# One layer of an attention and expert kernel on eight cores: rows of h replicated by copies and transpositions, masks loaded as bytes, first weights in contiguous halves

## The chip, the cores and the metric

The kernel runs as one program on the 8 cores of a Trainium2 chip. Each core computes 32 of the 256 tokens, and the cores do not talk to each other; each reads its own copy of all weights from memory. The metric is the device time in microseconds (us) of the slowest core. An undone step on one core does not count unless that core is, or becomes, the slowest.

## What is computed

The reference is one layer of a decoder trunk, for 256 tokens of width 1024, in float32:

```python
h_n = rmsnorm(h, norm_mix_g[l]);  proj = h_n @ w_in[l]           # q, k, v of two groups of 8 heads
o_a = dilated_window_attention(qa, ka, va)                       # masks "taps" / "untapped"
o_b = stick_breaking_attention(qb, kb, vb)                       # masks "earlier" / "later"
h = h + concat([rmsnorm(o_a, ...), rmsnorm(o_b, ...)]) @ w_out[l]
h = h + memory_cross_attention(rmsnorm(h, ...), rmsnorm(mem, ...), ...)
x_n = rmsnorm(h, norm_ffn_g[l])
h = h + peer_ffn(x_n, w_q_peer[l], peer_sub_keys[l], peer_u[l], peer_v[l])
```

`peer_ffn` scores 128 + 128 keys per head (8 heads), takes the 16 best of each, the 16 best sums of those, and so 16 experts per token and head. It reads one row of `u` and one of `v` for each expert, takes the dot product of the token's `x_n` with the `u` row, a gelu and a softmax weight, and adds up the `v` rows so weighed.

## The kernel before, in words

**Two streams of data.** The queue of SyncE (SP) loads x, the gains, 32 weight blocks of 1 MB (in the order of the table `ORDER`), the memory rows, the masks and the keys. The blocks go into a ring of 8 slots: block n waits until block n-8 was used (`w_used`). The first block is loaded as two halves, so that TensorE can begin with the first one. GpSimd's queue (POOL) then issues the gathers: 32 columns of experts, each a gather of 128 rows of 8 KB (the u and v rows of one expert lie side by side), at most 4 of them in flight; the last 4 columns are gathered as 8 halves.

**Order of the work.** It is written out by hand for each engine, with semaphores between them: projections of K_B, Q_B, K_A, Q_A; the two attentions; OUT0/OUT1; memory attention (V_MEM, O_MEM); then `project_pair(PEER0)`, `peer_scores(0)`, and on VectorE (DVE) `choose(0)`, which finds the experts of the first half of the heads. The first gather starts as soon as the first expert's number is there. `PEER2`, `peer_scores(1)` and `choose(1)` do the same for the second half while gathers run.

**Replicated h.** The 32 tokens of a core are needed four times over, on 128 partitions (4 groups of 2 heads each). Before, SP loads x of the 32 tokens four times into `h`; after `peer_scores(0)` TensorE adds together the joined outputs with `row_of` (4 matmuls of 256 columns), DVE adds them to `h` after `choose(0)` (`add_to_h`), ScalarE (ACT) takes the sum of squares, and DVE writes `x_rep = h * root * gain_row` with `gain_row`, the ffn gain loaded on all partitions. Then come the dot products of the first 4 columns (`dot_group(0)`), and the scale and weights of them.

**Masks.** `const` holds the float32 masks and a counter `iota_cand`, 1238 floats per partition. `gain` holds the gains and other columns, 309 floats per partition, with `sum_parts` (same-token matrix) among them. TensorE waits for `const` ahead of the `later` matmuls (L619), DVE ahead of L1215.

Lines of the profile that matter: L366 weight loads, L379 loads of h, L843 the rounded copy of a weight block by ACT (the first one of it on K_A's first block is the one spoken of below), L431 and L438 the gathers, L455 the projection of K_A, L712 the matmuls of V_MEM, L776 the sum of v rows, L867 `take_pair`, L762 the `row_of` matmuls.

## Time and profile before

| what | us |
|---|---|
| median of 3 runs (lowest, highest) | 231.02 (230.53, 231.3) |
| the profiled execution's own time | 231.65 |
| its span, first to last instruction, slowest core (core 5) | 229.8 |
| spans of cores 0 to 7 | 226.0, 227.8, 229.6, 225.4, 227.0, 229.8, 227.9, 229.4 |

A span is what the trace covers; 1.8 us of the execution lie outside it. Start times in the trace are counted from the core's first instruction. The profile names, for each instruction, how long its engine was idle ahead of it and what ended that; a wait for several semaphores is put down to the last one.

### The profile page before, as it was taken

The numbers are of one execution on the slowest core, as the hardware profiler recorded it, in microseconds if no ns is written. First come the engines' busy times: TensorE is split into PE (matmuls) and PEld (weight loads), VectorE is DVE, ScalarE is ACT, GpSimd is POOL, SyncE is SP. The second block draws the span as 40 slices with busy tenths as digits, with TensorE's granted clock in tenths as the row PEclk, the third lists the DMA queues.
The fourth block names the chain that finished last, engine by engine and source line by source line (L and its number), as shares of the span: only waits on it lengthen the run. The fifth ranks groups of instructions, "written<-read, shape, count | busy, mean of one in ns | idle before, by whom it ended". The sixth has DMA issues, their size and how long they took to land.

```text
span 229.8 us, 3892 instructions; the slowest of 8 cores (225.4 to 229.8 us)
## 1 busy us (share of the span) xinstructions
PE 142.5 (62%) x1520; PEld 101.1 (44%) x1520; DVE 128.1 (56%) x430; ACT 66.6 (29%) x167; POOL 45.8 (20%) x52
## 2 busy tenths in 40 slices
PE   5979999999889995999885125004432305060633
PEld 4869889887666873696452012002111101020200
DVE  0189884498365626321267678989524354444730
ACT  2781498737736541201022452020000000000000
POOL 3100000000000000000024144324334344457400
PEclk9999999999999999599999655555555756655575
DMA  5999999999999999999987999999999999999970
GB/s 143 273 346 336 326 328 350 351 332 344 318 269 386 338 334 329 345 344 301 346 295 238 285 309 338 336 346 351 339 345 332 354 342 345 344 346 322 278 302 26
DMA packets 11474, 72.48 MB, mean 315 GB/s; under 512 B 1344, under 2 KB 1600, under 8 KB 3776
## 3 DMA queue, kind: packets, MB, share of 16 engines
q1 hardware_dynamic: 6176, 38.61, 50.6%
q0 software_dynamic: 5184, 33.56, 43.2%
q8 instruction: 12, 0.20, 0.3%
q10 hardware_dynamic: 96, 0.07, 0.1%
q14 instruction: 6, 0.05, 0.1%
HBM read 72.10 MB, written 0.13 MB: 314 GB/s over the span
## 4 chain that ended last, share of the span: by engine, by line
DMA 34%; PE 25%; DVE 22%; ACT 8%; issue 5%; SPq 2%; POOL 1%; POOLq 1%; DVEq 0%; ACTq 0%
DMA room<-uv_rows,expert_i 20%; DMA room<-weights 9%; DMA room<-uv_rows,halved_i 5%; PE ps L455 5%; DVE room L1419 4%; PE ps L466 4%; PE ps L574 3%; DVE junk L1366 3%; ACT w_hi L843 2%; PE ps L544 2%; PE ps L702 2%; PE ps L776 1%; POOL room L438 1%; PE ps L551 1%; DVE ring_lo L1083 1%
## 5 line engine op out<-in xcount | busy, mean ns | idle before, releaser
L776 PE MATMUL ps<-room,k_memt 128*32 128x256 f32 x256 | 29.5, 627 | 63.6 <-DVE k_memt L1429 58.7
L1419 DVE SCALAR_TENSOR_TENSOR room<-room,mem_rows 128x1024 f32<-128x1024 f32 x32 | 38.6, 1223 | 29.6 <-DMA room<-uv_rows,expert_i 27.3
L776 PEld LDWEIGHTS ps<-room,k_memt 128*32 128x32 f32 x256 | 10.5, 163 | 82.1 <-DVE k_memt L1429 65.1
L431 POOL DMA_INDIRECT room<-uv_rows,expert_i x28 | 32.5, 1160 | 50.2 <-DMA room<-uv_rows,expert_i 36.0
L1030 ACT ACTIVATE acts<-dots 128x4 f32<-128x4 f32 (+1 forms) x9 | 1.8, 205 | 70.5 <-DVE room L1419 70.5
L341 POOL TENSOR_TENSOR stage<-stage 128x4 f32<-128x4 f32 x1 | 0.2, 201 | 108.0 <-DVE stage L1349 108.0
L1083 DVE TENSOR_TENSOR ring_lo<-room,w_hi 128x2048 fp32r<-128x2048 f32 x6 | 13.7, 2289 | 8.5 <-ACT w_hi L843 8.4
L466 PE MATMUL ps<-stage,x_rows 128*128 128x256 f32 x64 | 14.8, 384 | 1.2 <-ACT room L822 1.2
L544 PE MATMUL ps<-room,turned 128*32 128x256 f32 x192 | 12.5, 382 | 2.6 <-DMA room<-weights 1.7
L466 PEld LDWEIGHTS ps<-stage,x_rows 128*128 128x128 f32 x64 | 11.9, 190 | 3.9 <-ACT room L822 2.0
L574 PE MATMUL ps<-ident 128*128 128x128 f32 x74 | 12.3, 328 | 1.7 <-POOL ident L401 1.7
L574 PEld LDWEIGHTS ps<-ident 128*128 128x128 f32 x74 | 11.5, 241 | 2.5 <-POOL ident L401 1.7
L438 POOL DMA_INDIRECT room<-uv_rows,halved_i x8 | 10.1, 1268 | 3.9 <-PE ps L776 1.8
L843 ACT ACTIVATE w_hi<-room 128x2048 fp32r<-128x2048 f32 x5 | 9.6, 1913 | 3.6 <-DMA room<-weights 3.6
L1089 DVE SCALAR_TENSOR_TENSOR x_lo<-ps,gain,x_hi 128x128 fp32r<-128x128 f32 x16 | 4.4, 340 | 10.4 <-ACT x_hi L848 10.4
L544 PEld LDWEIGHTS ps<-room,turned 128*32 128x32 f32 x192 | 6.0, 109 | 7.9 <-issue 4.4
L822 ACT ACTIVATE room<-ps,gain 128x256 f32<-128x256 f32 x16 | 6.6, 468 | 4.6 <-PE ps L466 4.6
L526 PE MATMUL ps<-room,turned 128*32 128x128 f32 x192 | 6.9, 299 | 0.6 <-DVE turned L1285 0.6
L551 PE MATMUL ps<-ident,parts_sb 128*128 128x128 f32 x9 | 2.8, 352 | 7.0 <-ACT parts_sb L867 5.8
L1366 DVE SCALAR_TENSOR_TENSOR junk<-const,stage 128x54 f32<-128x54 f32 (+1 forms) x31 | 6.2, 253 | 0.1
L526 PEld LDWEIGHTS ps<-room,turned 128*32 128x32 f32 x192 | 5.6, 119 | 1.4 <-DVE turned L1285 0.8
L514 PE MATMUL ps<-x_hi,w_hi 128*128 128x256 f32 x32 | 4.5, 288 | 1.7 <-DVE w_hi L1134 1.3
(210 smaller groups left out, 252.0 us busy)
## 6 DMA issues: line engine op xcount, KB each, us to landing
room<-weights SPq DMA_DIRECT2D x31, 1024.0 KB, 16.3
x_rows<-x SPq DMA_DIRECT2D x2, 512.0 KB, 6.0
room<-weights SPq DMA_DIRECT2D x2, 512.0 KB, 10.2
mem_rows<-mem SPq DMA_DIRECT2D x1, 1024.0 KB, 24.4
stage<-keys SPq DMA_DIRECT2D x1, 1024.0 KB, 14.1
const<-consts SPq DMA_DIRECT2D x1, 619.0 KB, 26.5
normed<-x SPq DMA_DIRECT2D x4, 128.0 KB, 9.8
gain_row<-ffn_gain_row SPq DMA_DIRECT2D x1, 512.0 KB, 12.8
```

Of the source, the lines that this page charges most:

```text
L431: pool.indirect_dma_start(out=place, out_offset=None, in_=uv_rows, in_offset=bass.IndirectOffsetOnAxis(ap=expert_i[:, j // TOPK, j % TOPK: ...
L438: pool.indirect_dma_start(out=place[:, w * D:(w + 1) * D], out_offset=None, in_=halves, in_offset=bass.IndirectOffsetOnAxis(ap=halved_i[:, ...
L455: ins = pe.matmul(bank(b + t), x_[:, 4 * a + k, t * P:(t + 1) * P], w[:, k, :], start=(a == 0 and k == 0 and m == 0), stop=(a == 1 and k = ...
L466: ins = pe.matmul(ps[:, b, k % 2 * SEQ:][:, 0:SEQ], x_rows[:, s, k * P:(k + 1) * P], weighed[s], start=(s == 0), stop=(s == 1))
L526: ins = pe.matmul(ps[c * OWN:(c + 1) * OWN, b, 0:P], turned[:, 4 * a + k, :], raw_of(n)[:, k, c * P:(c + 1) * P], start=(first and k == 0) ...
L544: ins = pe.matmul(ps[c * OWN:(c + 1) * OWN, b, 0:2 * P].rearrange("p (u n) -> p u n", u=2), turned[:, 4 * a + k, :], both[:, :, k, c * P:( ...
L574: pe.matmul(ps[:, b, 0:P], ident[:], ident[:], start=True, stop=True)
L776: ins = pe.matmul(ps[q * OWN:(q + 1) * OWN, 5, 0:FQ], spread[:, j, :], gathered[j % GSLOTS][:, D + q * FQ:][:, 0:FQ], start=(j == 0), stop ...
L843: act.activation(hi_of(n), raw_of(n), ACT.Copy).then_inc(w_hi_ready, 1)
L1083: dve.tensor_tensor(lo_of(n), raw_of(n), hi_of(n).bitcast(F32), ALU.subtract).then_inc(w_lo_ready, 1)
L1366: step.on(dve.scalar_tensor_tensor(match[:, k, 0:n], iota_cand[:, 0:n], best_at[:, half, k:k + 1], cand_id[:, half, 0:n], ALU.is_equal, AL ...
L1419: dve.scalar_tensor_tensor(row, row, 1.0, x_rep, ALU.mult, ALU.mult, accum_out=dots[:, j:j + 1]).then_inc(dots_done, 1)
```

## The change

- `x_rep` and h on 128 partitions come from what is already on the chip. ACT copies `turned` (h times the ffn gain, one column block of 32 tokens for each 128 features) and `mixed` (h) four times side by side (`gained_four`, `h_four`), TensorE transposes each with 8 transpositions into PSUM (`turn_four`), ACT copies the first one to `x_rep` and takes the squares from the second. The root of the mean is no longer in `x_rep`; it is the scale of the gelu. The four loads of h, the load of `gain_row`, `row_of`, `add_to_h` and the multiplication into `x_rep` go. The wait of SP on `mem_rooted`, ahead of the h loads, goes too.
- The masks are loaded as bytes (1024 bytes per partition in place of 4952), and POOL widens them into `const` with 6 instructions. `not_earlier` and `untapped` are computed from `earlier` and `taps`. The same-token matrix is made by POOL with 4 `affine_select`, so the gains' load shrinks from 309 to 192 floats per partition.
- The first weight block lies in memory as two contiguous halves; each partition still gets a row of 4 KB per half, but the rows of a half follow each other.

```diff
             sp.dma_start(gain[:], cols).then_inc(loaded_small, 16)
-            sp.dma_start(ring[0][:, 0:FIRST], weights[0][:, 0:FIRST]).then_inc(first_loaded, 16)
-            sp.dma_start(ring[0][:, FIRST:], weights[0][:, FIRST:]).then_inc(w_loaded[0], 16)
+            first_parts = weights[0].rearrange("(a r) (b n) -> a (r b) n", a=2, b=2)
+            sp.dma_start(ring[0][:, 0:FIRST], first_parts[0]).then_inc(first_loaded, 16)
+            sp.dma_start(ring[0][:, FIRST:], first_parts[1]).then_inc(w_loaded[0], 16)
...
-            sp.dma_start(const[:], consts).then_inc(loaded_const, 16)
-            load_weights(PLACE[Q_A, 0], PLACE[OUT0, 0])
-            sp.wait_ge(mem_rooted, NT)
-            for r in range(REP):
-                sp.dma_start(h[r * OWN:(r + 1) * OWN, :], x[0:OWN]).then_inc(h_loaded, 16)
-            sp.dma_start(gain_row[:], ffn_gain_row.partition_broadcast(P)).then_inc(gain_loaded, 16)
-            load_weights(PLACE[OUT0, 0], PLACE[Q_MEM, 0])
+            sp.dma_start(flag_bytes[:], flags).then_inc(loaded_const, 16)
+            load_weights(PLACE[Q_A, 0], PLACE[Q_MEM, 0])
...
+            pool.wait_ge(loaded_const, 16)
+            pool.tensor_scalar(constant("later"), flag("later"), -1.0, None, ALU.mult).then_inc(flags_widened, 1)
+            pool.tensor_copy(constant("earlier"), flag("earlier")).then_inc(flags_widened, 1)
...
-            pe.wait_ge(row_of_ready, QUADS)
-            for n in range(2):
-                for c in range(2):
-                    ins = pe.matmul(ps[:, 4 + n, c * 2 * P:(c + 1) * 2 * P], row_of[:, 2 * n + c, :],
-                                    out_parts.rearrange("p n c -> p (n c)"), start=True, stop=True)
-                ins.then_inc(out_joined, 1)
+            turn_four(1, gained_four, 5, rep_turned)
+            turn_four(2, h_four, 2, h_rows_turned)
...
+            act.wait_ge(turned_ready, 4)
+            for src, four in ((turned, gained_four), (mixed, h_four)):
+                act.activation(four.rearrange("p (k r t) -> p k r t", k=KD, r=REP),
+                               src.unsqueeze(2).broadcast_to([P, KD, REP, OWN]), ACT.Copy).then_inc(four_ready, 1)
             take_pair(PEER0)
...
-            dve.wait_ge(loaded_const, 16)
+            dve.wait_ge(flags_widened, 6)
...
-            add_to_h()
             dve.wait_ge(h_rooted, 2)
             shifted_means(15, 1, P)
             newton(15, 1, P, h_scaled)
-            dve.wait_ge(gain_loaded, 16)
-            dve.wait_ge(h_scaled, 2)
-            chain(dve.scalar_tensor_tensor(x_rep, h, root_of[:, 15:16], gain_row[:], ALU.mult, ALU.mult))
-            finish_gates(0)
+            dve.wait_ge(rep_ready, 1)
             for m in range(BETWEEN):
                 dot_group(m)
+                if m == 0:
+                    finish_gates(0)
```

On ACT, between the memory attention's last copy (`own_mem`) and the second list of candidates (L1010 before, L1034 after), this stands before:

```order
L985 ACTIVATE own_mem<-ps 128x128 [waits m_out]
L867 ACTIVATE parts_sb<-ps 128x256 [waits w_used]
L991 ACTIVATE stage<-ps 128x128 [waits qp_turned] x2
L1010 ACTIVATE stage<-stage 128x8 [waits ids_ready]
L1010 ACTIVATE stage<-stage 128x4 x2
L1010 ACTIVATE stage<-stage 128x8 [waits ids_ready]
```

and this after:

```order
L1005 ACTIVATE own_mem<-ps 128x128 [waits m_out]
L1017 ACTIVATE x_rows<-turned 128x1024 [waits turned_ready]
L1017 ACTIVATE normed<-x_rows 128x1024
L887 ACTIVATE parts_sb<-ps 128x256 [waits w_used]
L1011 ACTIVATE stage<-ps 128x128 [waits qp_turned] x2
L1034 ACTIVATE stage<-stage 128x8 [waits ids_ready]
L1034 ACTIVATE stage<-stage 128x4 x2
L1038 ACTIVATE mem_rows<-ps 128x1024 [waits rep_turned]
L818 ACTIVATE normed,mean_of<-ps 128x1024 [waits h_rows_turned]
```

Two copies of 1024 elements came in ahead of `take_pair(PEER0)` (L867, after L887), and the copy to `x_rep` and the squares now stand ahead of the second list of candidates, where before the squares stood behind it.

On POOL, from the end of its set-up to the first gather, this stands before:

```order
L405 MEMSET row_of 128x512
L409 COPY row_of<-gain 32x128 [waits loaded_small,pool_step]
L409 COPY row_of<-gain 32x128 x3
L341 TENSOR_TENSOR stage<-stage 128x4 [waits ids_ready,row_of_ready]
L431 DMA room<-uv_rows,expert_i 128x2048 [waits experts_ready] x3
```

and this after:

```order
L406 MEMSET sum_parts 128x128
L409 AFFINE_SELECT sum_parts<-sum_parts 128x128 [waits pool_step] x4
L419 TENSOR_SCALAR const<-flag_bytes 128x512 [waits loaded_const]
L420 CAST const<-flag_bytes 128x64
L421 TENSOR_SCALAR const<-flag_bytes 128x64
L423 CAST const<-flag_bytes 128x256
L424 TENSOR_SCALAR const<-flag_bytes 128x256
L426 CAST const<-flag_bytes 128x54
L345 TENSOR_TENSOR stage<-stage 128x4 [waits ids_ready]
L447 DMA room<-uv_rows,expert_i 128x2048 [waits experts_ready] x3
```

POOL now widens 1206 elements per partition after the masks have landed; the gathers stand in the same order behind.

On SP's queue, from the memory rows to the keys, this stands before:

```order
L374 DMA mem_rows<-mem 128x2x1024
L375 DMA const<-consts 128x1238
L366 DMA room<-weights 128x2048 x2
L366 DMA room<-weights 128x2048 [waits w_used] x8
L379 DMA normed<-x 32x1024 [waits mem_rooted]
L379 DMA normed<-x 32x1024 x3
L380 DMA gain_row<-ffn_gain_row 128x1024
L366 DMA room<-weights 128x2048 [waits w_used] x2
L384 DMA stage<-keys 128x2048 [waits a_scores]
```

and this after:

```order
L380 DMA mem_rows<-mem 128x2x1024
L381 DMA flag_bytes<-flags 128x1024
L370 DMA room<-weights 128x2048 x2
L370 DMA room<-weights 128x2048 [waits w_used] x10
L385 DMA stage<-keys 128x2048 [waits a_scores]
```

Five loads and one wait went out from between the weight loads.

## Rows read from the trace of the kernel before

**Rows 1.** The page: DMA busy tenths, GB/s in 40 slices, the gathers' queue.

```profile
DMA  5999999999999999999987999999999999999970
GB/s 143 273 346 336 326 328 350 351 332 344 318 269 386 338 334 329 345 344 301 346 295 238 285 309 338 336 346 351 339 345 332 354 342 345 344 346 322 278 302 26
...
q0 software_dynamic: 5184, 33.56, 43.2%
```

**Rows 2.** Chain that ended last, core 5: start us, length us, what.

```profile
5.83 20.22 DMA room<-weights
26.07 1.92 ACT w_hi L843
...
160.15 11.90 DMA room<-uv_rows,expert_i
```

**Rows 3.** DMA issues: count, KB each, median us from issue to landing.

```profile
const<-consts SPq DMA_DIRECT2D x1, 619.0 KB, 26.5
normed<-x SPq DMA_DIRECT2D x4, 128.0 KB, 9.8
gain_row<-ffn_gain_row SPq DMA_DIRECT2D x1, 512.0 KB, 12.8
...
gain<-cols SPq DMA_DIRECT2D x1, 154.5 KB, 7.4
```

**Rows 4.** Stretches of core 5; last three columns: granted clock, DMA share, GB/s.

```profile
60.00:68.00 8.00, 7.40 (x170) 5.97 (x169) 2.73 (x6) 4.20 (x6) 0.00 (x0) 1.00 1.02 277
90.00:98.00 8.00, 6.71 (x58) 5.11 (x59) 2.86 (x13) 2.21 (x9) 0.00 (x0) 0.57 0.99 337
120.00:121.00 1.00, 0.44 (x9) 0.00 (x0) 0.94 (x11) 0.00 (x0) 0.73 (x2) 1.00 0.10 41
121.00:122.00 1.00, 0.00 (x0) 0.00 (x0) 0.96 (x7) 0.00 (x0) 0.73 (x2) 1.00 0.04 16
130.00:200.00 70.00, 19.86 (x178) 7.93 (x178) 43.79 (x153) 8.78 (x23) 26.30 (x22) 0.55 0.99 339
```

**Rows 5.** Stretches of core 7, same columns.

```profile
90.00:98.00 8.00, 6.46 (x99) 5.37 (x92) 3.62 (x17) 2.80 (x10) 0.00 (x0) 1.00 0.99 335
...
120.00:121.00 1.00, 0.55 (x12) 0.06 (x4) 0.93 (x7) 0.00 (x0) 0.91 (x1) 1.00 0.80 270
```

**Rows 6.** Timeline of POOL, first gather: core 5.

```profile
119.30 1.12 POOL L431 DMA_INDIRECT room<-uv_rows,expert_i  x1 [0.59 <-issue]
```

**Rows 7.** The same of core 7.

```profile
117.38 1.12 POOL L431 DMA_INDIRECT room<-uv_rows,expert_i  x1 [0.59 <-issue]
```

**Rows 8.** Timeline of core 5, 0 to 46 us, in order of time.

```profile
8.60 0.85 SPq L375 DMA_DIRECT2D const<-consts  x1
9.23 1.31 POOL L409 COPY row_of<-gain 32x128 f32<-32x128 f32 x4 [6.61 <-DMA gain<-cols]
12.09 0.69 DVE L1134 CAST w_hi<-room 128x1024 fp32r<-128x1024 f32 x1 [0.59 <-DMA room<-weights]
28.04 2.14 PE L455 MATMUL ps<-w_hi,x_hi 128*128 128x512 f32 x8 [0.42 <-ACT w_hi L843]
33.77 1.91 PE L567 MATMUL ps<-ident,mem_rows 128*128 128x128 f32 x16
39.48 0.69 DVE L1215 SCALAR_TENSOR_TENSOR stage<-ps,stage 128x512 f32<-128x512 f32 x1 [1.59 <-ACT stage L914]
42.79 1.89 PE L619 MATMUL ps<-stage,const 128*128 128x256 f32 x8
```

**Rows 9.** The same projection on core 2.

```profile
28.52 1.67 PE L455 MATMUL ps<-w_hi,x_hi 128*128 128x512 f32 x6 [1.37 <-ACT w_hi L843]
```

**Rows 10.** Timeline of core 5, 104 to 130 us.

```profile
105.24 4.55 SPq L366 DMA_DIRECT2D room<-weights  x4
...
111.17 0.29 DVE L1285 TENSOR_TENSOR turned<-x_rows,gain 128x128 f32<-128x128 f32 x1
114.71 0.38 ACT L867 ACTIVATE parts_sb<-ps 128x256 f32<-128x256 f32 x1 [7.53 <-PE ps L544]
...
116.58 1.99 PE L762 MATMUL ps<-normed,row_of 128*128 128x256 f32 x8
...
129.16 1.06 ACT L798 ACTIVATE normed<-normed 128x1024 f32<-128x1024 f32 x1 [4.39 <-DVE normed L1275]
```

More of the change, by code:

```diff
@@ L20 @@
 U32 = mybir.dt.uint32
+U8 = mybir.dt.uint8
 ALU = mybir.AluOpType
@@ L105 @@
 _at = 0
-for _name, _n in (("same_token", OWN), ("taps", SEQ),
-                  ("untapped", SEQ), ("earlier", NT * OWN), ("not_earlier", NT * OWN), ("later", NT * SEQ),
-                  ("iota_cand", NCAND)):
+for _name, _n in (("earlier", NT * OWN), ("later", NT * SEQ), ("taps", SEQ), ("iota_cand", NCAND),
+                  ("not_earlier", NT * OWN), ("untapped", SEQ)):
     CONST[_name] = slice(_at, _at + _n)
@@ L123, in on, with hybrid_layer @@
         return self.n
-def hybrid_layer(nc, x, mem, weights, keys, ffn_gain_row, cols, consts, uv_rows, out):
+def hybrid_layer(nc, x, mem, weights, keys, cols, flags, uv_rows, out):
     with ExitStack() as ctx:
@@ L740, in peer_queries, with turn_four @@
                     pe.wait_ge(qp_ready, n - 1)
-                turn_part(parts_sb[:, n % 2, :], (4, 3)[n % 2]).then_inc(qp_turned, 1)
+                turn_part(parts_sb[:, n % 2, :], (4, 7)[n % 2]).then_inc(qp_turned, 1)
+            def turn_four(n, src, b, done):
+                pe.wait_ge(four_ready, n)
+                for k in range(KD):
+                    ins = pe.transpose(ps[:, b + k // 4, (k % 4) * P:][:, 0:P], src[:, k * P:(k + 1) * P], ident[:])
+                ins.then_inc(done, 1)
             def peer_scores(half):
@@ L1011, in _ @@
                                        bias=top_id[:, 0, one[0], one[1]:one[1] + 1]).then_inc(cand_id_ready, 1)
-            act.wait_ge(h_ready, 2)
-            squares(h, 15, D, h_rooted, squared)
+                if not late:
+                    act.wait_ge(rep_turned, 1)
+                    act.activation(x_rep, bank(5, 2), ACT.Copy).then_inc(rep_ready, 1)
+                    act.wait_ge(h_rows_turned, 1)
+                    squares(bank(2, 2), 15, D, h_rooted, squared)
             take_pair(PEER2)
@@ L1018, in _ @@
                 rows = slice(q * OWN, (q + 1) * OWN)
[L1019 removed]
+                act.activation(h_quarters[rows, :], ps[rows, 2 + q // 2, q % 2 * FQ:][:, 0:FQ],
+                               ACT.Copy).then_inc(quartered, 1)
             def gates(half):
@@ L1029, in gelu @@
                 act.wait_ge(dots_done, last)
-                act.activation(acts[:, first:last], dots[:, first:last], ACT.Gelu).then_inc(gelu_done, 1)
+                act.activation(acts[:, first:last], dots[:, first:last], ACT.Gelu,
+                               scale=root_of[:, 15:16]).then_inc(gelu_done, 1)
             gates(0)
@@ L1269, in _ @@
                                      ALU.mult, ALU.add).then_inc(taken[OUT0], 1)
-            def add_to_h():
-                for n in range(2):
-                    dve.wait_ge(out_joined, n + 1)
-                    two = h.rearrange("p (n c j) -> p c n j", n=2, c=QUADS)[:, 2 * n:2 * n + 2]
-                    dve.tensor_tensor(two, two, ps[:, 4 + n, :].rearrange("p (c n j) -> p c n j", c=2, n=2),
-                                      ALU.add).then_inc(h_ready, 1)
             def gained(n, b, gains):
```

82 lines of the change are left out of this document (46 added, 36 removed).

## Prediction

> **What bounds the kernel now.** I read the page's slices of DMA first, then the chain that ended last, then stretches of single microseconds around the first gather, on several cores, and last the timeline of each engine where the change touches it.
>
> The DMA slices look like a kernel that is bound by its transfers: nine tenths or more nearly everywhere, 330 to 350 GB/s [rows 1]. The chain says otherwise for half of the time. It runs over a DMA until 26.07 (the load of K_A's first block), then over no DMA at all until 160.15 [rows 2]: TensorE, ACT and DVE hand the work to each other, and the weights lie ready. The gathers are the second half: 33.56 MB [rows 1], and from 130 to 200 us the DMA share is 0.99 at 339 GB/s [rows 4]. So the span is three pieces: a front bound by the first loads, a middle bound by computation that ends with the first gather (119.30 on core 5 [rows 6]), and gathers bound by bandwidth, which last the same however early the weights were in.
>
> What joins the pieces is the decisive place. The last weight blocks and the first gathers can overlap, and then bytes saved ahead are time saved. On core 5 they don't: between 120 and 122 us the DMA engines are almost idle, share 0.10 and 0.04 [rows 4]. The weights are all in and the first gather's rows have not begun. On core 7 they do: in the same microsecond its engines are at 0.80 [rows 5], and its first gather was issued at 117.38 [rows 7]. Core 7 gains 119.30 - 117.38 = 1.92 us on core 5 there and ends only 229.8 - 229.4 = 0.4 us earlier; so about 1.5 us of its time is the overlap. The head start of core 7 has a reason of its own: from 90 to 98 us core 5's granted clock is 0.57 (much of it at the lower level, 1.2 GHz) and core 7's is 1.00 (2.4 GHz) [rows 4, 5]. Nothing in the change touches that stretch.
>
> **The change part by part.**
>
> *Bytes.* The masks go from 128 x 4952 to 128 x 1024 bytes, 0.50 MB less; the gains from 128 x 1236 to 128 x 768, 0.06 MB less; the four loads of h and `gain_row` were 4 x 128 KB + 512 KB [rows 3], 1.05 MB. Together 1.61 MB, at 339 GB/s 4.75 us of all DMA engines. The h and gain loads also ran slowly: 60 to 68 us moved 277 GB/s [rows 4], 8 x (339 - 277) / 339 = 1.5 us more. So the weight stream could be up to 6.2 us ahead at its end.
>
> *How much of it is worth anything.* The last four weight blocks are issued from 105.24 on [rows 10], since they wait for V_MEM's matmuls to free slots, which is computation. Four blocks of 1.05 MB take 4.2 / 0.339 = 12.4 us, with about 2 us from issue to first byte (an estimate from the first gather: issued at 119.30, engines idle until 122 [rows 6, 4]) 105.2 + 2 + 12.4 = 119.6. Before, they were in at about 120 [rows 4]. So most of the saved time turns into idle engines ahead of 107 us, and on core 5 the gathers start when they start: this term is 0. On a core like 7 the overlap goes, 1.5 us.
>
> *The front.* K_A's first block has 0.06 MB less ahead of it: 0.2 us. The contiguous halves move as many bytes in rows of 4 KB as before; the trace has no such load of weights to compare, so I bound it: nothing if the order of addresses doesn't matter, and at most what DVE waited for the first half, 0.59 us [rows 8], since behind that stand DVE's own instructions. I take 0.3, in the middle. TensorE waited 0.42 us for K_A's block on core 5 and 1.37 on core 2 [rows 8, 9], so an earlier block is worth no more than that unless the projections before it also start earlier, which they do with the first half. Front: 0.5 us, bounds 0.0 and 1.4.
>
> *Two copies on ACT ahead of `take_pair(PEER0)`.* This is on the path to the first gather. A pass of 1024 elements (L798) takes 1.06 us [rows 10]; two take 2.1. They can start when `turned` is complete, 111.17 + 0.29 = 111.46, so they end near 113.6. ACT was idle for 7.53 us until 114.71 [rows 10]. Hidden, with 1.1 us to spare; without that cover they would cost 2.1.
>
> *Transpositions.* 8 of them take 1.91 us (each is two entries of the 16 [rows 8]), so 16 take 3.8 against 1.99 for the `row_of` matmuls [rows 10]: PEER2 starts 1.8 us later, at 120.4. It waits for its weights until about then anyway, and what comes of it (`choose(1)`) has all the gathers of the first half of the heads to hide behind. 0. If it weren't hidden: 1.8.
>
> *ACT's squares ahead of the second candidates.* The second transposition ends near 116.6 + 3.8 = 120.4; squares and two small steps, 1.06 + 0.2 + 0.5, end at 122.2. The candidates are for the experts 8 to 15, whose gathers come many microseconds later. 0.
>
> *DVE.* `add_to_h` and the pass to `x_rep` go (some 2.4 us), and the first dot products start earlier. From 130 on the gathers set the pace (share 0.99 [rows 4]) and DVE is busy 43.79 of 70 us there. 0.
>
> *Widening on POOL.* `const` lands at 8.60 + 26.5 = 35.1 us [rows 8, 3]; the bytes somewhat before. POOL then has 1206 elements. Nothing in the trace widens bytes. From above: the four copies of 128 elements take 1.31 us [rows 8], 2.6 ns per element with all overhead, 3.1 us; if reading bytes doubles that, 6.2. From below 0. I take 3.1: ready at 38.2. DVE needs them at 39.48, and TensorE's `later` matmuls, at 42.79, need DVE's two passes of 0.69: a delay of up to 42.79 - 39.48 - 1.4 = 1.9 us is still free. Hidden, up to 39.48 + 1.9 - 35.1 = 6.3 us of widening.
>
> *SP's wait for `mem_rooted`.* It only held weight loads that nobody waited for. 0.
>
> **The sum.** Core 5 type: -0.5. Core 7 type: -0.5 - 1.5 = -2.0. In the profiled execution core 5 stays the slowest, 229.8 - 0.5 = 229.3; core 7 would be at 227.4. The profiled execution (231.65) is 0.6 above the median (231.02), so in other executions the slow stretch of the clock falls elsewhere and the slowest core is sometimes of the other kind. For the median I take -1.0, between the two and nearer to the core that leads here: **230.0 us**. Own range 228.9 to 230.6.
>
> **The rivals.**
>
> *The bytes count in full.* If the gathers are in truth held by the weight stream on all cores, the time falls by 4.75 us to 226.3. For it: the DMA slices [rows 1]. Against it: the two idle microseconds [rows 4]. The Trainium skill ("SBUF — State Buffer", section "A bandwidth-pool intuition that's wrong") says that HBM is almost always the end-to-end bottleneck; by that rule the saved 1.61 MB would be saved time, 226.3. The trace agrees for the gathers and not for the middle. Chance 0.13.
>
> *The front gives more.* From 0 to 10 us the transfers run far below their later rate (143 in the first slice of 5.75 us and 273 in the next, against 346 [rows 1]). If the strided rows of the first half are the reason, the half lands 1 us or more earlier, TensorE starts earlier, and everything behind moves: -1.5 to -2.5 on core 5 too, 229.0. Against it: only 0.59 us of waiting for that half shows. Chance 0.15.
>
> *No change.* The front gives 0.2 or less, and the slowest core is nearly always one whose clock fell, with idle engines ahead of the gathers: 231.0 - 0.2 = 230.8. Chance 0.20.
>
> *Slower: the widening is late.* If POOL takes three times my figure, 9.4 us, `later` and `earlier` are 3.1 us late for TensorE at 42.79, and the whole middle moves: 231.0 + 3.1 - 0.5 = 233.6. It decides from 6.3 us on. For it: nothing in the trace has POOL read bytes. Against it: 3.1 is already from the costliest row. By the Trainium skill ("SBUF — State Buffer", section "Who interferes with whom") POOL and a DVE instruction with two SBUF inputs exclude each other; one such pass of DVE in its way would add about 2 us to 3.1, still inside 6.3. Chance 0.08.
>
> **How the numbers follow.** A difference under 0.3% (0.69 us) can hardly be told from none here. The likeliest case has 0.44; its own range crosses the 0.69 line, so I count 0.27 of it as faster and 0.17 as same. Faster 0.27 + 0.13 + 0.15 = 0.55; same 0.17 + 0.20 = 0.37; slower 0.08. The range leaves out the slower case and about half of the first rival: 227.2 to 231.4.
>
> **What would show it.** Right: on each core a stretch of idle DMA engines ahead of the first gather's rows, longer than before, and another near 105 us; the first gather about 0.5 us earlier than before at the same clock; from the first gather to the end 110.5 us on core 5's kind, and core 7's 112.0 fallen to the same; ACT still idle ahead of `take_pair(PEER0)`; the widening done before 39.5 us. Wrong: the first gather's time unmoved or later, with TensorE waiting for `later` or ACT's copies ending after 114.7; or gathers that take clearly less or more time than before from first to last, for which I have no term.

## The result, and the profile after

| | before | after |
|---|---|---|
| median of 33 runs each (lowest, highest), us | 231.0 (229.87, 232.21) | 229.95 (228.69, 231.96) |
| ratio (95% interval) | | 0.9956 (0.994 to 0.9973) |
| profiled execution, its own time | 231.65 | 229.8 |
| span of core 5, the slowest in both | 229.8 | 228.0 |
| mean of the 8 cores' spans | 227.9 | 226.0 |

The change makes the kernel 0.44% faster, 1.05 us. Both profiled executions have core 5 as the slowest, so its rows can be laid beside each other. Executions in which one die was disturbed are left out of the ratios here and below, and where the one profile of a kernel is of such an execution (`before_halves`, and cores 0 to 3 of `after_early`) only rows that it leaves untouched are used.

The page after has the same shape as before [rows 1]: the slices of DMA busy tenths and GB/s, then the two queues (packets, MB, share).

```profile
DMA  5999999999999999994988999999999999999970
GB/s 144 308 333 323 345 341 326 332 351 332 352 292 331 332 309 318 323 342 138 295 336 270 275 303 348 351 344 333 348 346 335 351 354 338 349 339 313 287 323 27
...
q1 hardware_dynamic: 5840, 37.00, 49.0%
q0 software_dynamic: 5184, 33.56, 43.4%
```

The gathers' 33.56 MB are what they were; the loads' queue now moves 37.00 MB. The second slice moves 308 GB/s where it moved 273, and one slice in the middle has fallen from 301 to 138: an idle stretch that was not there. This is the issue of the two halves (count, KB each, median us to landing); before it was 10.2 us.

```profile
room<-weights SPq DMA_DIRECT2D x2, 512.0 KB, 8.4
```

**Front.** The timeline of core 5 after, in order of time (start, length, engine, line; in brackets the engine's idle time ahead of it and what ended that):

```profile
10.64 0.68 DVE L1163 CAST w_hi<-room 128x1024 fp32r<-128x1024 f32 x1
25.07 1.91 ACT L863 ACTIVATE w_hi<-room 128x2048 fp32r<-128x2048 f32 x1 [2.19 <-DMA room<-weights]
27.04 2.11 PE L471 MATMUL ps<-w_hi,x_hi 128*128 128x512 f32 x8 [0.55 <-ACT w_hi L863]
30.36 2.28 DVE L1112 TENSOR_TENSOR ring_lo<-room,w_hi 128x2048 fp32r<-128x2048 f32 x1
31.59 2.41 POOL L419 TENSOR_SCALAR const<-flag_bytes 128x512 f32<-128x512 uint8 x1 [27.51 <-DMA flag_bytes<-flags]
...
34.78 0.40 POOL L423 CAST const<-flag_bytes 128x256 f32<-128x256 uint8 x1
35.26 1.07 POOL L424 TENSOR_SCALAR const<-flag_bytes 128x256 f32<-128x256 uint8 x1
36.39 0.23 POOL L426 CAST const<-flag_bytes 128x54 f32<-128x54 uint8 x1
38.44 0.69 DVE L1244 SCALAR_TENSOR_TENSOR stage<-ps,stage 128x512 f32<-128x512 f32 x1 [1.58 <-ACT stage L934]
41.74 1.89 PE L636 MATMUL ps<-stage,const 128*128 128x256 f32 x8
```

DVE's first rounded copy starts at 10.64 where it started at 12.09 after a wait of 0.59 [rows 8]; there is no wait now, and DVE's first instruction, which waits for ACT and, behind that, for the gains, starts at 9.60 in place of 10.37. ACT's copy of K_A's first block, still released by its load, starts at 25.07 (26.07 [rows 2]), TensorE's projection at 27.04 (28.04 [rows 8]), the `later` matmuls at 41.74 (42.79): the whole front is 1.0 us earlier. The widening takes 5.0 us and ends at 36.6, 1.8 us ahead of DVE. Its first instruction (L419) is long because it starts inside a pass of DVE that reads two operands from SBUF, the memory on the chip (L1112), and ends 1.36 us behind that pass. On core 7 it starts earlier in the pass and is longer by as much:

```profile
30.00 2.28 DVE L1112 TENSOR_TENSOR ring_lo<-room,w_hi 128x2048 fp32r<-128x2048 f32 x1
30.74 2.91 POOL L419 TENSOR_SCALAR const<-flag_bytes 128x512 f32<-128x512 uint8 x1 [26.66 <-DMA flag_bytes<-flags]
```

Where no such pass is in its way (core 3 of `after_again`, core 7 of `after_loads_2`) it takes 1.51 us.

**Middle.** The same core around the first gather:

```profile
110.47 1.06 ACT L1017 ACTIVATE x_rows<-turned 128x1024 f32<-128x1024 f32 x1 [4.31 <-DVE turned L1307]
111.43 1.04 ACT L1017 ACTIVATE normed<-x_rows 128x1024 f32<-128x1024 f32 x1
113.69 0.38 ACT L887 ACTIVATE parts_sb<-ps 128x256 f32<-128x256 f32 x1 [1.22 <-PE ps L561]
115.56 1.09 PE L764 MATMUL ps<-ident,x_rows 128*128 128x128 f32 x8
116.48 1.04 PE L764 MATMUL ps<-ident,normed 128*128 128x128 f32 x8
117.42 0.20 POOL L345 TENSOR_TENSOR stage<-stage 128x4 f32<-128x4 f32 x1 [80.79 <-DVE stage L1371]
117.79 1.17 POOL L447 DMA_INDIRECT room<-uv_rows,expert_i  x1 [0.17 <-issue]
121.47 1.53 PE L561 MATMUL ps<-room,turned 128*32 128x256 f32 x23 [2.08 <-DMA room<-weights]
```

And two rows of before that are needed beside them, POOL's instruction ahead of the first gather (L341 before, L345 after) and TensorE's wait for a block of PEER2:

```profile
118.51 0.20 POOL L341 TENSOR_TENSOR stage<-stage 128x4 f32<-128x4 f32 x1 [107.96 <-DVE stage L1349]
122.10 2.02 PE L544 MATMUL ps<-room,turned 128*32 128x256 f32 x26 [1.67 <-DMA room<-weights]
```

POOL's small sum comes 1.09 us earlier (118.51 to 117.42): the front's 1.0 and next to nothing more. The first gather comes 1.51 us earlier (119.30 [rows 6] to 117.79). The other 0.42 us are POOL's own: between its sum and the gather it was idle for 0.59 us [rows 6], and now for 0.17.

**The DMA engines of core 5** after (the last columns are granted clock, DMA share, GB/s), beside [rows 4]:

```profile
90.00:98.00 8.00, 7.45 (x67) 5.85 (x67) 2.37 (x12) 2.39 (x9) 0.00 (x0) 0.59 0.99 324
98.00:110.00 12.00, 10.81 (x160) 9.08 (x160) 3.10 (x8) 0.65 (x2) 0.00 (x0) 1.00 0.71 238
104.00:106.00 2.00, 1.51 (x44) 1.24 (x37) 0.00 (x0) 0.49 (x2) 0.00 (x0) 1.00 0.00 0
120.00:121.00 1.00, 0.00 (x0) 0.00 (x0) 0.96 (x7) 0.48 (x2) 0.73 (x2) 1.00 0.37 66
130.00:200.00 70.00, 18.64 (x168) 7.31 (x172) 41.79 (x149) 4.75 (x10) 28.77 (x23) 0.53 0.99 340
```

The clock between 90 and 98 us is the same (0.59 against 0.57). From 104 to 106 us nothing at all is transferred. From 98 to 110 us core 5's DMA engines were busy all the time before (share 0.97) and have a share of 0.71 now, 3.5 idle us in 12; that is where most of this core's saved bytes went. On core 7, whose clock was 1.00 in both, they were not lost in this way. These are its rows from before and after:

```profile
98.00:110.00 12.00, 10.81 (x168) 8.73 (x170) 3.09 (x8) 0.64 (x2) 0.00 (x0) 1.00 1.01 349
```

```profile
98.00:110.00 12.00, 10.81 (x185) 7.90 (x187) 2.88 (x7) 2.65 (x4) 0.00 (x0) 1.00 0.94 301
```

So it is on the other cores: after the change, the three whose granted clock stayed at 1.00 from 88 to 98 us (3, 6 and 7) are idle for 0.6 to 1.0 us between 98 and 112 us, the five where it fell (0.66 to 0.83) for 1.6 to 3.8; before, every core for under 0.9. A core whose clock falls turns most of the saved bytes into idle time in the middle; one whose clock stays up doesn't, though what it gains in the end is uneven: core 7's span fell by 3.7 us, core 3's, with 1.00 in both, grew by 1.5.

From the first gather to the end it is 228.0 - 117.79 = 110.2 us on core 5, against 110.5. On core 7 the first gather is at

```profile
114.82 1.17 POOL L447 DMA_INDIRECT room<-uv_rows,expert_i  x1 [0.17 <-issue]
```

and 225.7 - 114.82 = 110.9 us follow, against 229.4 - 117.38 = 112.0. One core's figure for this stretch says little: before it lies between 108.9 and 112.0 on the eight cores, after between 107.7 and 111.4, and on cores 2 and 3 it grew by 1.4 and 2.5 us.

Over the 8 cores, from the same rows of each: K_A's projection starts at 27.83 in the mean before and 26.58 after (-1.26 before rounding); from there to the first gather it is 89.84 and 89.42 (-0.42); from there to the end 110.19 and 109.97 (-0.22). The span falls by 1.9 in the mean. A mean over the cores isn't the metric, but it holds less of the luck of a single core. It is still one execution of each kernel; the medians of 33 differ by 1.05.

### The profile page after: what moved, and what is told of

It reads as the page before. It is cut to its first block, busy times and chain, and to the rows that moved or that the text cites. A ratio compares the mean times of both kernels' runs of the same rounds, so it can differ in the third digit from the quotient of the medians.

```text
span 228.0 us, 3911 instructions; the slowest of 8 cores (223.0 to 228.0 us)
## 1 busy us (share of the span) xinstructions
PE 141.7 (62%) x1528; PEld 102.0 (45%) x1528; DVE 125.4 (55%) x427; ACT 70.2 (31%) x170; POOL 51.8 (23%) x58
## 3 DMA queue, kind: packets, MB, share of 16 engines
q0 software_dynamic: 5184, 33.56, 43.4%
## 4 chain that ended last, share of the span: by engine, by line
DMA 45%; PE 25%; DVE 10%; issue 6%; ACT 6%; POOL 3%; SPq 2%; POOLq 1%; DVEq 0%; ACTq 0%
DMA room<-uv_rows,expert_i 32%; DMA room<-weights 8%; PE ps L471 5%; DMA room<-uv_rows,halved_i 5%; PE ps L482 4%; POOL room L454 3%; PE ps L591 3%; ACT w_hi L863 2%; PE ps L561 2%; PE ps L719 2%; SPq L370 1%; DVE ring_lo L1112 1%; PE ps L796 1%; PE ps L568 1%; PE ps L495 1%
## 5 line engine op out<-in xcount | busy, mean ns | idle before, releaser
L447 POOL DMA_INDIRECT room<-uv_rows,expert_i x28 | 33.7, 1203 | 48.0 <-DMA room<-uv_rows,expert_i 36.0
L1058 ACT ACTIVATE acts<-dots,root_of 128x4 f32<-128x4 f32 (+1 forms) x9 | 2.7, 297 | 74.7 <-DVE room L1441 74.7
L1112 DVE TENSOR_TENSOR ring_lo<-room,w_hi 128x2048 fp32r<-128x2048 f32 x6 | 13.7, 2289 | 9.0 <-ACT w_hi L863 8.9
L345 POOL TENSOR_TENSOR stage<-stage 128x4 f32<-128x4 f32 x1 | 0.2, 198 | 80.8 <-DVE stage L1371 80.8
L591 PE MATMUL ps<-ident 128*128 128x128 f32 x74 | 12.9, 338 | 1.7 <-POOL ident L402 1.7
L561 PE MATMUL ps<-room,turned 128*32 128x256 f32 x192 | 11.8, 381 | 3.0 <-DMA room<-weights 2.1
L591 PEld LDWEIGHTS ps<-ident 128*128 128x128 f32 x74 | 12.2, 253 | 2.5 <-POOL ident L402 1.7
L1118 DVE SCALAR_TENSOR_TENSOR x_lo<-ps,gain,x_hi 128x128 fp32r<-128x128 f32 x16 | 4.4, 341 | 9.6 <-ACT x_hi L868 9.6
L419 POOL TENSOR_SCALAR const<-flag_bytes 128x512 f32<-128x512 uint8 x1 | 2.4, 2412 | 27.5 <-DMA flag_bytes<-flags 27.5
L1118 DVE SCALAR_TENSOR_TENSOR m_lo<-ps,gain,m_hi 128x128 fp32r<-128x128 f32 x16 | 4.3, 342 | 2.1 <-ACT m_hi L868 2.1
```

What stands on the lines that cost most here:

```text
L447: pool.indirect_dma_start(out=place, out_offset=None, in_=uv_rows, in_offset=bass.IndirectOffsetOnAxis(ap=expert_i[:, j // TOPK, j % TOPK: ...
L561: ins = pe.matmul(ps[c * OWN:(c + 1) * OWN, b, 0:2 * P].rearrange("p (u n) -> p u n", u=2), turned[:, 4 * a + k, :], both[:, :, k, c * P:( ...
L591: pe.matmul(ps[:, b, 0:P], ident[:], ident[:], start=True, stop=True)
L1112: dve.tensor_tensor(lo_of(n), raw_of(n), hi_of(n).bitcast(F32), ALU.subtract).then_inc(w_lo_ready, 1)
L1118: ins = dve.scalar_tensor_tensor(lo[at_], ps[:, b, k % 4 * P:(k % 4 + 1) * P], gains[:, k:k + 1], hi[at_].bitcast(F32), ALU.mult, ALU.subt ...
```

## The experiments

Three theories. **F**: only the front counts, and saved bytes later on are idle time. **O**: saved bytes count where the last weights would run into the first gathers (or the middle would wait for weights), and nowhere else. **B**: every byte counts. The kernels ran in three groups, each on a chip of its own, with the kernel before among them. The size of the ratio depends on the chip, so kernels are compared within a group.

### Group 1: each part by itself

`before_halves` is the kernel before with contiguous halves alone:

```diff
-            sp.dma_start(ring[0][:, 0:FIRST], weights[0][:, 0:FIRST]).then_inc(first_loaded, 16)
-            sp.dma_start(ring[0][:, FIRST:], weights[0][:, FIRST:]).then_inc(w_loaded[0], 16)
+            first_parts = weights[0].rearrange("(a r) (b n) -> a (r b) n", a=2, b=2)
+            sp.dma_start(ring[0][:, 0:FIRST], first_parts[0]).then_inc(first_loaded, 16)
+            sp.dma_start(ring[0][:, FIRST:], first_parts[1]).then_inc(w_loaded[0], 16)
```

> The kernel before with one part of the change: the first weight block lies in memory as two contiguous halves. No byte less is loaded. Theory F (the front: the gain is that the first half lands sooner, and with it TensorE, K_A's block and the first gather): 0.7 to 1.0 us faster than the kernel before, ratio 0.9957 to 0.997; DVE's first rounded copy (L1134) starts about 1 us earlier than 10.5 to 12.6. Theory B (the bytes count, in proportion): 0 us, ratio 1.000. Theory O (the gain is the overlap of the last weights with the first gathers that goes): 0 us.

`after_strided` is the changed kernel with that edit undone.

> The kernel after with the first block's halves strided again, as before. Theory F: it gives back 0.7 to 1.0 us, ratio to the kernel before 0.998 to 1.000, and DVE's first rounded copy goes back to 10.5 to 12.6 us. Theories B and O: as the kernel after, 0.9956.

`rep_only` is the changed kernel with strided halves, float masks (603 KB) and wide gains, so what is left is the new way to `x_rep`, and POOL's `affine_select` for the same-token matrix:

```diff
-            sp.dma_start(flag_bytes[:], flags).then_inc(loaded_const, 16)
+            sp.dma_start(const[:], flags).then_inc(loaded_const, 16)
...
-            dve.wait_ge(flags_widened, 6)
+            dve.wait_ge(loaded_const, 16)
```

> The kernel after with float masks, the gains' load of 309 floats and strided first halves as before: what is left of the change is that h's replicated rows come from copies and transpositions, without the loads of h and gain_row (1.05 MB less). Theory F: within 0.3 us of the kernel before (ratio 0.9987 to 1.001). Theory B: 1.05 of the 1.61 MB, two thirds of the gain, 0.7 us or more faster (ratio 0.997 or less; 3.1 us, 0.9866, if bytes count in full). Theory O: the weights end up to 3 us earlier, gain 0.5 to 1 us on cores whose clock doesn't fall, ratio 0.996 to 0.998.

`after_loads` is the changed kernel with 1.05 MB loaded as h and `gain_row` were, into tiles that only stand in for them; ACT's copies wait for the first four.

```diff
-            load_weights(PLACE[Q_A, 0], PLACE[Q_MEM, 0])
+            load_weights(PLACE[Q_A, 0], PLACE[OUT0, 0])
+            sp.wait_ge(mem_rooted, NT)
+            for r in range(REP):
+                sp.dma_start(h_four[r * OWN:(r + 1) * OWN, :], x[0:OWN]).then_inc(spare_h, 16)
+            sp.dma_start(spare[:], x[0:1].partition_broadcast(P)).then_inc(spare_gain, 16)
+            load_weights(PLACE[OUT0, 0], PLACE[Q_MEM, 0])
```

> The kernel after with five useless loads in the old places: x of 32 tokens four times and one row spread over 128 partitions, 1.05 MB, behind the same wait on mem_rooted. Nobody needs what they bring. Theory F: as the kernel after, ratio 0.9956 within 0.001. Theory B: two thirds of the gain is given back, ratio 0.9985 or above. Theory O: 0.5 to 1 us given back, 0.998 to 1.000.

| kernel | halves | masks, gains | ratio to before (interval) | DVE's first copy | K_A's projection |
|---|---|---|---|---|---|
| rep_only | strided | wide | 0.9887 (0.9808 to 0.9967) | 11.98 | 28.80 |
| before_halves | contiguous | wide | 0.9939 (0.9856 to 1.0023) | 10.87 | 27.98 |
| after_strided | strided | narrow | 0.9829 (0.9776 to 0.9882) | 11.53 | 27.70 |
| after_loads | contiguous | narrow | 0.9892 (0.9843 to 0.9941) | 10.54 | 27.15 |

The last two columns are start times in us, means over 8 cores. These are the rows for core 5, in that order of kernels; DVE's copy first, then the projection:

```profile
13.06 0.69 DVE L1148 CAST w_hi<-room 128x1024 fp32r<-128x1024 f32 x1 [1.75 <-DMA room<-weights]
29.59 1.65 PE L456 MATMUL ps<-w_hi,x_hi 128*128 128x512 f32 x6 [1.03 <-ACT w_hi L848]
```

```profile
10.78 0.68 DVE L1135 CAST w_hi<-room 128x1024 fp32r<-128x1024 f32 x1
28.93 2.11 PE L456 MATMUL ps<-w_hi,x_hi 128*128 128x512 f32 x8 [2.14 <-ACT w_hi L844]
```

```profile
11.17 0.69 DVE L1162 CAST w_hi<-room 128x1024 fp32r<-128x1024 f32 x1 [1.02 <-DMA room<-weights]
27.14 2.11 PE L470 MATMUL ps<-w_hi,x_hi 128*128 128x512 f32 x8 [0.44 <-ACT w_hi L862]
```

```profile
10.79 0.68 DVE L1172 CAST w_hi<-room 128x1024 fp32r<-128x1024 f32 x1
28.34 2.11 PE L479 MATMUL ps<-w_hi,x_hi 128*128 128x512 f32 x8 [2.05 <-ACT w_hi L871]
```

The contiguous halves end DVE's wait for the first one on all cores of `before_halves` and `after_loads` (and of the changed kernel above); in the later groups it comes back on some, at 0.2 to 1.1 us. The means say that the copy starts 1.0 to 1.1 us earlier, and K_A's projection 0.6 to 0.8 earlier. Narrow masks and gains bring the projection 0.8 to 1.1 us forward. So the front has two parts of about equal size.

That is what the traces show; the ratios don't follow it. `after_strided` is no worse than any other, at 0.9829 below all that was expected of it, and contiguous halves alone can't be told from no change (two executions). So no ratio here shows that the earlier front of the contiguous halves makes the kernel faster. `rep_only`, with the old front, lies with its whole interval below what F gave it (0.9987 to 1.001), so F alone fails here already; of O's 0.996 to 0.998 the interval reaches only the edge. The expectations took the 0.9956 of the first measurement over to this chip, where it doesn't hold: `after_loads` lies below all that was expected of it as well, and the changed kernel itself wasn't in this group to compare with. `after_loads` gives back 0.6% of what `after_strided` has, 1.5 us, but the intervals overlap; the next group settles that one.

### Group 2: the bytes again, and the clock

`after_again` is the changed kernel; `after_loads_2` and `before_halves_2` are the same edits as above. `after_warm` adds matmuls that nobody uses in three places where TensorE waits during the memory attention:

```diff
             project_pair(OUT0, 0, BANK_OF[OUT0], True, True)
+            keep_warm(6, 5)
             turn_sums(2, taken[OUT0])
+            keep_warm(3, 5)
...
                 if a == 0:
+                    keep_warm(5, 5)
                     sums_of_squares(5)
```

> The kernel after, unchanged, to stand beside the next runs on the same chip. Theory O with F: 1 us faster than before where the transfers run at 340 GB/s (ratio 0.9956); on a chip with slower transfers (335 GB/s from 130 to 200 us) the last weights overlap the first gathers on all cores, and it is 2 to 3.5 us faster (0.985 to 0.991).

> The kernel after with the 1.05 MB of useless loads, once more beside the kernel after itself. Theory O (bytes count only by the overlap of the last weights with the first gathers): 0.5 to 1.5 us slower than the kernel after, with 0.5 to 1 MB of gathered rows moved before the last weight is in, and first gathers at the same time as in the kernel after. Theory B (bytes count in full): 3.1 us slower, and the first gather later. Theory F alone: no slower.

> The kernel before with contiguous first halves alone, once more. Theory F: 0.5 to 1 us faster than the kernel before; DVE's first rounded copy near 10.6 us on all cores. Theory O alone: no change, since a first gather that starts sooner only waits longer behind the weights.

> The kernel after with 14 more matmuls of TensorE (identity by identity, results unused) in its three idle stretches from 86 to 90 us, ahead of the place where half of the cores show a granted clock of 0.5 for some 6 us. If the low clock follows the idle stretches, no core falls to 0.5 there, the first gather comes 2.5 us sooner on those cores, and the kernel is 1 to 2 us faster than the kernel after; if it doesn't, the clock falls as before and the kernel is the same within 0.3 us, or slower by what the extra matmuls delay (up to 0.3 us).

| kernel | ratio to before (interval) | first gather | from there to the end |
|---|---|---|---|
| after_again | 0.9862 (0.9831 to 0.9892) | 117.1 | 110.8 |
| after_loads_2 | 0.9959 (0.9925 to 0.9992) | 118.0 | 112.4 |
| before_halves_2 | 1.0126 (1.0047 to 1.0206) | 119.6 | 112.3 |
| after_warm | 0.9882 (0.9818 to 0.9945) | 116.5 | 111.1 |

(Last columns: us, means over 8 cores.) Two things stand out. On this chip the whole change is worth 1.4%, three times the 0.44% above. And 1.05 MB put back cost 0.97% of 235.07, 2.3 us; the intervals don't touch. Theory F, which has nothing for them, falls. The size lies between O's 0.5 to 1.5 and B's 3.1. 1.05 MB at this chip's 335 GB/s are 3.1 us, and these loads are also slow ones: from 60 to 68 us the cores move 274 GB/s in the mean, against 325 without them, which is 1.3 us more. So about half of the full price was paid. Core 6 shows where the bytes went, in `after_again` and then in `after_loads_2`:

```profile
102.00:108.00 6.00, 4.81 (x81) 3.15 (x76) 1.36 (x5) 0.65 (x2) 0.00 (x0) 1.00 0.94 340
116.00:124.00 8.00, 4.90 (x72) 2.47 (x62) 7.20 (x61) 5.12 (x18) 4.43 (x5) 1.00 0.87 303
130.00:200.00 70.00, 20.05 (x184) 8.00 (x188) 41.31 (x149) 4.75 (x10) 27.80 (x23) 0.57 0.99 335
```

```profile
102.00:108.00 6.00, 5.51 (x110) 4.42 (x113) 0.85 (x2) 0.64 (x2) 0.00 (x0) 1.00 1.01 344
116.00:124.00 8.00, 4.36 (x48) 3.00 (x46) 7.13 (x56) 4.51 (x15) 4.19 (x5) 0.81 0.98 329
```

With the bytes back, both stretches are full, ahead of the gathers and under the first of them, and what no longer fits lands on the gathers (110.8 to 112.4 us). This core's clock was 1.00 in `after_again`, so it had little idle time to fill; on all eight cores the idle time from 98 us to the first gather is 0.0 to 0.2 us with the bytes and 0.2 to 3.4 us without. O had the first gather at the same time; it is 0.9 us later. What no longer fits shows in the middle too, as waits for PEER0's second block ahead of the first gather: on 3 cores of `after_loads_2`, and on all 8 of `before_halves_2`, 0.4 to 3.2 us each, as on 6 cores of `after_loads` and 3 of `before_halves` in group 1. In the profiles of the kernel before, of the changed kernel and of `after_again` no core has such a wait. Core 7 of `before_halves_2`:

```profile
112.95 1.93 PE L545 MATMUL ps<-room,turned 128*32 128x256 f32 x32 [2.16 <-DMA room<-weights]
```

Its first gather follows at 119.52.

So "the middle is bound by computation" holds only with a margin: with 1.1 to 1.6 MB more to load and transfers at 329 to 337 GB/s the weights are late there too. `before_halves` gave 0.9939 in group 1 and 1.0126 here, where O expected no change and F 0.5 to 1 us less. Each rests on few executions: two there, three here (235.75, 236.36 and 239.25 us). Its front is early both times, and these waits may be where it loses it again; whether the kernel before waits as long on these chips isn't known, since its only profile was taken where the transfers run at 340. So why the same edit comes out on different sides stays open.

`after_warm` closes the clock's dip. Core 5 from 88 to 98 us, in `after_again` and then in `after_warm`:

```profile
88.00:98.00 10.00, 8.63 (x97) 6.77 (x98) 3.66 (x16) 2.81 (x10) 0.00 (x0) 0.66 0.97 320
```

```profile
88.00:98.00 10.00, 9.25 (x143) 7.36 (x136) 5.80 (x22) 2.15 (x8) 0.00 (x0) 1.00 1.01 329
```

The granted clock is 1.00 here and on all other cores in this stretch. The first gather comes 0.6 us earlier in the mean (2.5 were expected on the cores with the dip), and the rest takes 0.3 longer; 1 to 2 us were expected of the kernel, and the ratio isn't better than that of `after_again`. Its interval (three executions) reaches from 1 us faster than that to 2 us slower. So a gain from a faster middle isn't shown, nor that there is none.

### Group 3: the same bytes early and late

`after_early` adds one unused, contiguous load of 1.05 MB behind Q_A's blocks, `after_tail` the same load behind the last weights:

```diff
-            load_weights(PLACE[Q_A, 0], PLACE[Q_MEM, 0])
+            load_weights(PLACE[Q_A, 0], PLACE[OUT0, 0])
+            sp.dma_start(spare[:], weights[1]).then_inc(spare_loaded, 16)
+            load_weights(PLACE[OUT0, 0], PLACE[Q_MEM, 0])
```

```diff
             load_weights(PLACE[Q_MEM, 0], NW)
+            sp.dma_start(spare[:], weights[1]).then_inc(spare_loaded, 16)
```

`after_flight6` sets `IN_FLIGHT` from 4 to 6.

> The changed kernel once more, on the chip of this group, as the base of the three others. Every theory: ratio to the kernel before between 0.983 and 0.997. On a chip whose transfers are a little slower nearer to the lower end.

> The changed kernel, and one more load of 1.05 MB, contiguous, that nobody uses, in SP's queue ahead of OUT0's block; it stands before the idle stretch of the DMA engines near 104 to 106 us. In full it is 1.05 / 0.338 = 3.1 us of all engines. Theory O (a byte counts only where it delays the last weights into the first gathers, or makes the middle wait): the idle stretch takes 1 to 1.5 us of it, the rest lengthens the overlap: 1.2 to 2.0 us over the changed kernel. Theory B (all bytes count): 3.1. Theory F (only the front counts): 0, since it stands behind the front.

> The same load of 1.05 MB, behind the last block of weights in SP's queue, so behind the idle stretch of the DMA engines and in the middle of the first gathers. Theory O: nothing swallows it, 3.1 us over the changed kernel on cores whose first gathers follow closely on the weights, a little less where the engines are idle before the gathers; 2.2 to 3.1. Theory B: 3.1, as for the early one. Theory F: 0. So O alone has the tail cost over 1 us more than the early one.

> The changed kernel with 6 gathers in flight in place of 4. The windows from 130 to 200 us already have the DMA engines at 0.99; what there is to gain is the stretch just behind the first gather, 118 to 124 us, where the engines are at 0.4 to 0.7 for some 2 us. All theories: within 0.3 percent of the changed kernel, at best 0.5 us faster.

| kernel | ratio to before (interval) | over after_again_2, us |
|---|---|---|
| after_again_2 | 0.9883 (0.9846 to 0.992) | |
| after_early | 0.9932 (0.9901 to 0.9962) | 0.0049 x 232.22 = 1.1 |
| after_tail | 0.9969 (0.9942 to 0.9995) | 0.0086 x 232.22 = 2.0 |
| after_flight6 | 0.9891 (0.9847 to 0.9936) | 0.2 |

The order is O's: the late load costs more than the early one, and both less than 3.1. Both sizes are just under O's ranges (1.2 to 2.0, and 2.2 to 3.1), and they are 0.9 apart where O said over 1. The interval of the early load overlaps a little with both others, so the ratios alone separate only the late load from none. The traces say more. Core 6 of `after_again_2`, `after_early` and `after_tail`:

```profile
102.00:108.00 6.00, 5.41 (x109) 3.86 (x108) 0.73 (x2) 0.64 (x2) 0.00 (x0) 1.00 0.71 225
116.00:124.00 8.00, 6.15 (x74) 3.06 (x72) 7.10 (x59) 4.81 (x16) 4.17 (x5) 1.00 0.74 255
130.00:200.00 70.00, 18.52 (x172) 7.51 (x176) 41.13 (x148) 4.75 (x10) 26.23 (x23) 0.60 0.99 340
```

```profile
102.00:108.00 6.00, 5.50 (x110) 3.95 (x108) 0.69 (x1) 0.64 (x2) 0.00 (x0) 1.00 0.86 291
116.00:124.00 8.00, 5.76 (x75) 3.30 (x73) 7.10 (x57) 4.71 (x16) 4.19 (x5) 1.00 0.90 289
```

```profile
102.00:108.00 6.00, 4.96 (x106) 3.54 (x99) 1.01 (x2) 0.64 (x2) 0.00 (x0) 1.00 0.76 279
116.00:124.00 8.00, 6.21 (x69) 2.49 (x67) 7.14 (x61) 5.21 (x18) 4.20 (x5) 1.00 0.96 309
```

The early load fills idle time ahead of 108 us (share 0.71 to 0.86), the late one can't and fills the stretch of the first gathers (0.74 to 0.96). On cores 4 to 7 the time from the first gather to the end is in the mean 109.5, 109.6 and 111.4 us, the span 225.1, 225.3 and 228.1. So the early load cost 0.2 us there, the late one 1.9 behind the first gather and 1.2 ahead of it, where no load was added: that part is from one execution to the next.

The idle time that the early load fills on core 6 is 0.9 us of its 3.1. More of it goes where the share shows nothing. Core 6 from 50 to 98 us, in `after_again_2` and then in `after_early`:

```profile
50.00:98.00 48.00, 42.95 (x560) 33.21 (x559) 25.10 (x86) 22.87 (x62) 0.00 (x0) 0.93 0.99 321
```

```profile
50.00:98.00 48.00, 43.38 (x560) 33.27 (x559) 25.34 (x86) 22.86 (x62) 0.00 (x0) 0.93 1.00 335
```

On cores 4 to 7 it is 324 against 333 GB/s in the mean, so 0.4 MB of the 1.05 pass in the same time at the same share. The load is contiguous, and comes at the same place of the queue as the slow loads of `after_loads_2`, whose price (2.3 us, on another chip) isn't to be compared with its 1.1. Six gathers in flight change nothing that can be measured.

## Why the prediction was right, and which of its steps missed

The forecast was 230.0 us and the median is 229.95. The mechanism held in outline: three pieces, a gain in the front, idle engines in the middle on the core that leads, a little behind the first gather. That it comes within 0.05 us is luck: the front gave twice what was forecast, 0.42 us at POOL had no term, and with both (1.0 + 0.1 + 0.4 + 0.3) the sum for core 5 is 1.8 us, which is what its span shows and the median of 33 runs (1.05) doesn't.

- **Bytes, and how much of them counts: held on core 5, not on each core.** The idle stretch was forecast near 105 to 107 us and is at 104 to 106. It was to be seen on each core; on the three with a clock of 1.00 it is all but missing. Core 5's gathers were to last as long as before and last 0.3 us less. Core 7's were to lose 1.5 and lost 1.1, but as cores 2 and 3 gained more than that, this confirms nothing; core 7's span fell by 3.7 us where 2.0 were forecast, 2.0 of it in the front (K_A's projection from 28.71 to 26.68). Group 3 is the test by experiment: a saved byte is worth less ahead of the idle stretch than behind it, in both places less than its full price. What the steps also left out is how near the edge this is: on group 2's chip, transfers of 335 GB/s in place of 340 go with 1.4% for the change, and the middle of kernels with the old bytes waits for weights. But group 3's chip has 340 too (its row of 130 to 200 us above) and 1.2%. So the transfers' later rate doesn't explain the spread between 0.44% and 1.4%, and it stays open.
- **The last weights: about right, read by the wrong row.** The share of 0.10 and 0.04 from 120 to 122 us was taken to mean that the weights were all in, but TensorE was released for its block of PEER2 only at 122.10 before, and at 121.47 after: 0.6 us earlier, where the forecast (119.6 against 120) had 0.4. The stretch of idle engines ahead of the first gather's rows did not get longer. It got shorter and less empty: the share from 120 to 121 us is 0.37 where it was 0.10, and in the 6 us from the first gather on, 2.0 us are idle in place of 2.7.
- **The front, forecast 0.5, is the step that was mis-sized.** It gave 1.0 on core 5 and 1.26 in the mean. I took 0.2 for the bytes ahead of K_A's block, by the gains' 0.06 MB alone; masks and gains together gave 0.8 to 1.1 in group 1. I had treated the queue as strictly one after the other, and `const` as out of K_A's way; but it was issued at 8.60 [rows 8], long before K_A's block had landed, and its 619 KB may have shared the engines with that block. Masks and gains weren't tried apart, so this cause isn't shown. I took 0.3 for the halves, by DVE's wait of 0.59; group 1 has 0.6 to 0.8 for them at K_A's projection. DVE's copy moved by 1.45 us on core 5, 0.59 of it the wait and 0.77 because DVE's work ahead of it started earlier. In this the rival "the front gives more" had half of the mechanism (the halves' rows, 1.0 to 1.1 us at DVE's copy). Its -1.5 to -2.5 is what the profiled executions show (-1.8); the medians show -1.05.
- **A term that was missing:** 0.42 us at POOL ahead of the first gather (below).
- **ACT's copies: right.** Forecast end 113.6 with 1.1 us to spare; they end at 112.5 after a front that is 1.0 earlier, and ACT is still idle for 1.22 us ahead of `take_pair(PEER0)`.
- **Transpositions: over-sized.** 3.8 us forecast, 2.1 measured for 16 of them, against 1.99 for the old matmuls. The row of 16 entries [rows 8] was 16 transpositions; I had read it as 8.
- **Widening: under-sized and still hidden.** 3.1 us forecast, 5.0 measured, bounds 0 to 6.2. About 0.9 of it is waiting: the first instruction took 2.41 us where it takes 1.51 with no pass of DVE in its way. That is the exclusion which the rival "Slower" names, and on POOL's side the trace bears it out. The bytes arrived at 31.6 in place of 35.1 us, so 38.44 - 31.59 + 1.9 = 8.75 us of widening were free, not 6.3. The slower rival was 3.7 us from its point.
- **DVE, SP, squares: 0.** No row speaks against it; none was tried by itself.
- **The rival "bytes in full", 226.3:** wrong for this kernel by its median. On one core it isn't far off: core 7's span fell by 3.7 of the 4.75 us, but core 3's, at the same clock, grew. The Trainium skill ("SBUF — State Buffer", section "A bandwidth-pool intuition that's wrong") calls HBM almost always the end-to-end bottleneck. By it both loads of group 3 would cost 3.1 us. The runs have 1.1 and 2.0, so the measurement stands against it for two thirds of the early load and one third of the late one.

## What to carry to other kernels

Where a stream of loads runs ahead of computation, ask of each saved byte which idle stretch of the DMA engines it would widen and which collision it would shorten. A dummy load at either place shows what a byte is worth there: here 1.1 us ahead of the idle stretch and 2.0 us behind it, for a full price of 3.1. Look at several cores, since the same stretch was empty on cores whose clock had fallen and full on the others. Look at GB/s beside the share: at a share of 0.99 to 1.00 the engines moved 324 or 333 GB/s. At the front, loads queued behind the awaited block may count as well.
